# Byte offsets of weights and inputs in SBUF, and the order of three product passes, in a four-layer kernel

### Which function is being tuned?

```python
def peer_ffn(h, w_q, sub_keys, u, v):
    q = (h @ w_q).astype(f32).reshape(bsz, s, PEER_HEADS, 2, PEER_DKEY // 2)
    ...
    def one_chunk(args):
        hc, ec, gc = args
        act = jax.nn.gelu(jnp.einsum('td,ted->te', hc, u[ec]).astype(f32), approximate=False)
        return jnp.einsum('te,ted->td', (gc * act).astype(v.dtype), v[ec])

def second_block(...):
    ...
        hn = rmsnorm_2(h, ln_mlp[i])
        h = h + jnp.square(jax.nn.relu(hn @ mlp_w1[i])) @ mlp_w2[i]
```

### What was edited?

The unused buffers get other lengths and some places in shared buffers other starts, so that operands begin at other byte offsets within 128 bytes. The offsets below follow from the lengths in the code.

| operand | before | after |
|---|---|---|
| low parts of weights and of expert blocks | 0 | 0 |
| high parts of weights, in `high` | 32 | 0 |
| high parts of weights, and token products, in `hot` | 96 | 0 |
| high parts of expert blocks | 32 | 0 |
| high parts of inputs in `uvr` and `consts` | 0 | 96 |
| low parts of inputs, in `ht` | 64 | 32 |
| inputs kept in `rest` (last product of a layer, branches) | 0 | 0 |

In the products written as three passes the second and the third change places: low weights with the high input now come before high weights with the low input.

```diff
-        sb("phase_of_low", 16)
+        sb("phase_of_low", 8)
         ht, ht_r = two_views("ht", DC * T)
         sb("phase_of_high", 24)
-        high, high_r = two_views("high", 2 * D + 24)
-        sb("phase_of_hot", 24)
+        high, high_r = two_views("high", 2 * D)
         hot, hot_r = two_views("hot", 2 * 2 * GRP * P)
-        sb("phase_of_consts", 8)
+        sb("phase_of_consts", 24)
         consts, consts_r = two_views("consts_sb", sum(CONST_COLS.values()))
...
                             mm(out, wh, x_high[:, k, :], start=st, stop=False)
-                            mm(out, wh, x_low[:, k, :], start=False, stop=False)
-                            m = mm(out, wl, x_high[:, k, :], start=False, stop=en)
+                            mm(out, wl, x_high[:, k, :], start=False, stop=False)
+                            m = mm(out, wh, x_low[:, k, :], start=False, stop=en)
...
                                 mm(out, x_high[:, k, tok], w_high[:, k, cols], start=(k == 0), stop=False)
-                                mm(out, x_high[:, k, tok], w_low[:, k, cols], start=False, stop=False)
-                                m = mm(out, x_low[:, k, tok], w_high[:, k, cols], start=False, stop=(k == kc - 1))
+                                mm(out, x_low[:, k, tok], w_high[:, k, cols], start=False, stop=False)
+                                m = mm(out, x_high[:, k, tok], w_low[:, k, cols], start=False, stop=(k == kc - 1))
...
-            z.h_high = parts(uvr_r[:, 6144:8192])
+            z.h_high = parts(uvr_r[:, 6168:8216])
...
-        HIGH_PHASE = ((0, 0, 8),) * DEPTH
+        HIGH_PHASE = ((0, 0, 0),) * DEPTH
...
             mm(out, w_high, x_high, start=start, stop=False, **kw)
-            mm(out, w_high, x_low, start=False, stop=False, **kw)
-            return mm(out, w_low, x_high, start=False, stop=stop, **kw)
+            mm(out, w_low, x_high, start=False, stop=False, **kw)
+            return mm(out, w_high, x_low, start=False, stop=stop, **kw)
...
-            z.h_high = parts(uvr_r[:, 4096:4096 + DC * T])
-            z.relu = [parts(uvr[:, 6144 + i * 512:6144 + (i + 1) * 512]) for i in range(2)]
-            z.act = [parts(uvr[:, 7168 + i * 512:7168 + (i + 1) * 512]) for i in range(2)]
+            z.h_high = parts(uvr_r[:, 4120:4120 + DC * T])
+            z.relu = [parts(uvr[:, 6176 + i * 512:6176 + (i + 1) * 512]) for i in range(2)]
+            z.act = [parts(uvr[:, 7200 + i * 512:7200 + (i + 1) * 512]) for i in range(2)]
```

More of the change, by code:

```diff
@@ L2572, in second_places @@
             z, r = Z(), Scratch(True)
-            r.more = 6144
+            r.more = 6176
             z.sq, z.rs6 = r.mat(8), r.mat(6)
@@ L2601, in second_places @@
             u_at = pad_at + 12 * 258
-            z.u0, z.u12 = parts(at(u_at, 1024)), parts(uvr[:, 6144:8192])
+            z.u0, z.u12 = parts(at(u_at, 1024)), parts(uvr[:, 6176:8224])
             z.u = [z.u0[:, c, :] for c in range(4)] + [z.u12[:, c, :] for c in range(8)]
@@ L2634, in second_places @@
             z.mix_high, z.mix_low = split_at_(base + 3072, 2048), split_at_(base + 5120, 2048)
-            z.mn, z.mn_low = parts(uvr[:, 6144:8192]), parts(uvr_r[:, 6144:8192])
-            z.mn_high, z.mem_rs = split_at_(SCR_N - 2048, 2048), z.rs6[:, 5:6, :]
-            assert base + 7168 <= SCR_N - 2048
+            z.mn, z.mn_low = parts(uvr[:, 6184:8232]), parts(uvr_r[:, 6184:8232])
+            z.mn_high, z.mem_rs = split_at_(SCR_N - 2056, 2048), z.rs6[:, 5:6, :]
+            assert base + 7168 <= SCR_N - 2056
             back(after_norm)
```

### What did one profiled run look like?

How to read it: one execution, slowest core, us unless ns; L and a number is a source line. 1 busy time by engine, 2 the same in 40 slices (tenths; PEclk the granted TensorE clock), 3 DMA queues, 4 the chain that set the end, 5 groups by cost and what they waited for, 6 DMA issues and landing times.

```text
span 3390.2 us, 56032 instructions
## 1 busy us (share of the span) xinstructions
PE 3271.2 (96%) x23252; PEld 3013.6 (89%) x23252; DVE 2116.7 (62%) x3187; ACT 1768.7 (52%) x2691; POOL 635.6 (19%) x260
## 2 busy tenths in 40 slices
PE   6999999999999889999999999999999999999999
PEld 6888999998888889999988886989999979899998
DVE  7755956657776557946655556575655456755554
ACT  4534556654454545566654555455455445555462
POOL 0001986650000006976620000000000000000000
PEclk9979999999999999999999999999999999999999
DMA  7533554458887424544455654433434733244355
GB/s 258 174 126 118 185 174 141 143 185 277 274 271 243 162 100 151 184 156 141 142 196 189 196 189 149 149 104 131 175 143 159 190 124 105 88 175 174 118 181 137
DMA packets 265519, 565.82 MB, mean 167 GB/s; under 512 B 15470, under 2 KB 94002, under 8 KB 264498
## 3 DMA queue, kind: packets, MB, share of 16 engines
q1 hardware_dynamic: 265268, 562.25, 50.1%
HBM read 561.16 MB, written 1.05 MB: 166 GB/s over the span
## 4 chain that ended last, share of the span: by engine, by line
PE 85%; DVE 7%; ACT 3%; DMA 2%; POOL 2%; issue 1%; DVEq 0%; ACTq 0%; SPq 0%
PE ps L405 8%; PE ps L407 8%; PE ps L406 7%; PE ps L2099 7%; PE ps L2100 7%; PE ps L2101 7%; PE ps L2184 7%; PE ps L2183 7%; PE ps L2185 7%; PE ps L2149 3%; PE ps L435 3%; POOL uvr_split L2506 2%; DVE ring_split L504 2%; PE ps L437 2%; PE ps L561 1%
## 5 line engine op out<-in xcount | busy, mean ns | idle before, releaser
L2506 POOL TENSOR_TENSOR uvr_split<-uvr,high_split 128x1024 fp32r<-128x1024 f32 x172 | 424.4, 2471 | 1012.4 <-ACT high_split L2230 1012.4
L2101 PE MATMUL ps<-consts_sb_split,uvr_split 128*128 128x256 f32 x2048 | 570.5, 279 | 0.0
L2230 ACT ACTIVATE high_split<-uvr 128x1024 fp32r<-128x1024 f32 x342 | 361.3, 1057 | 240.8 <-PE ps L2185 192.0
L407 PE MATMUL ps<-uvr_split,ring_split 128*128 128x256 f32 x1680 | 476.2, 283 | 0.0
L504 DVE TENSOR_TENSOR ring_split<-big,high_split 128x2048 fp32r<-128x2048 f32 x111 | 251.8, 2268 | 250.9 <-ACT high_split L496 250.0
L2100 PE MATMUL ps<-ht_split,high_split 128*128 128x256 f32 x1440 | 406.1, 282 | 0.0
L504 DVE TENSOR_TENSOR ring_split<-big,hot_split 128x2048 fp32r<-128x2048 f32 (+2 forms) x111 | 248.6, 2240 | 250.0 <-ACT hot_split L496 249.4
L2184 PE MATMUL ps<-uvr_split,hot_split 128*128 128x512 f32 x1024 | 403.4, 394 | 0.0
L2099 PE MATMUL ps<-consts_sb_split,high_split 128*128 128x256 f32 x1376 | 395.5, 287 | 2.8 <-ACT big L547 1.6
L2101 PEld LDWEIGHTS ps<-consts_sb_split,uvr_split 128*128 128x128 f32 x2048 | 385.5, 188 | 0.0
L547 ACT ACTIVATE big<-ps 128x512 f32<-128x512 f32 (+2 forms) x225 | 130.5, 580 | 360.3 <-PE ps L407 237.3
(11 more groups left out here) (498 smaller groups left out, 8371.4 us busy)
## 6 DMA issues: line engine op xcount, KB each, us to landing
uvr<-peer_uv SPq DMA_DIRECT2D x512, 512.0 KB, 3.8
big<-mlp_w SPq DMA_DIRECT2D x32, 2048.0 KB
big<-w_in SPq DMA_DIRECT2D x26, 2048.0 KB
uvr<-mod_w SPq DMA_DIRECT2D x62, 512.0 KB, 6.3
big<-peer_w_q SPq DMA_DIRECT2D x8, 2048.0 KB
big<-hy_w_in SPq DMA_DIRECT2D x6, 2048.0 KB
big<-mod_w SPq DMA_DIRECT2D x18, 512.0 KB, 5.0
big<-mod_w SPq DMA_DIRECT2D x8, 1024.0 KB
```

Source lines behind the costliest of these rows:

```text
L407: m = mm(out, wl, x_high[:, k, :], start=False, stop=en)
L2101: return mm(out, w_low, x_high, start=False, stop=stop, **kw)
L2506: GE.tensor_tensor(expert_low(L, j), expert(L, j), expert_high(L, j).bitcast(F32), ALU.subtract)\
```

### How long did it take before?

| | us |
|---|---|
| median of 3 runs | 3390.44 (3389.11 to 3402.34) |
| the profiled execution, its time | 3391.95 |
| the profiled execution, its span | 3390.2 |
| TensorE matmul busy | 3271.2 (96%) |
| TensorE weight load busy | 3013.6 (89%) |
| VectorE busy | 2116.7 (62%) |
| ScalarE busy | 1768.7 (52%) |
| GpSimd busy | 635.6 (19%) |

### What was expected?

The prediction took TensorE to set the time, busy nearly throughout both expert stages. Input moves and pass order counted 0, equal offsets in the output stage +2 of a possible +10 us: 3392 us, 8 times in 10 between 3335 and 3412.

### Did it help?

Run time stayed within half a per cent, up by 0.39%.

| | before | after |
|---|---|---|
| median of 11 runs each, us | 3392.11 (3388.84 to 3402.34) | 3407.84 (3401.74 to 3415.88) |
| ratio after/before, 95% interval | | 1.0039 (1.0027 to 1.0052) |
| the profiled execution, its time, us | 3391.95 | 3403.12 |
| its span, us | 3390.2 | 3401.3 |

The kernel is 0.4% slower: 15.7 us between the medians, 11.2 us between the two profiled executions.

A forecast was written before the change was run, and what follows sets the result against it.

The forecast's parts named there:

- the sum: Whole kernel: the expected total change, +2 us, from the output stage's equal offsets, most of whose estimated +10 us was left out.
- only the spacing of matmuls could move the time: TensorE: number, sizes and waits of instructions stay and other engines' copies are hidden, so only matmul spacing can act.
- three-pass products cost alike at offset differences of 32, 64 and 96: Linears and expert stage: 0.1178 and 0.1175 us a matmul, so moving inputs to 96 and 32 costs 0.
- exchanging the passes costs nothing: Three-pass products: swapping the second and third pass leaves their count and shape, so it adds no time.
- equal offsets in the output stage: Output stage, weights and blocks all at 0: 3.3 ns more in each of 3072 matmuls, +10 us if it fully shows.
- the discount: Output stage: most likely only part of the +10 us for equal offsets shows, so +2 us was counted.
- the sign that equal offsets are dear: Last product's seven pairs, input and low weights both at 0: 0.350 us each against 0.347, an estimated 3.3 ns more.
- The strongest way to the other side: Some 17,000 short matmuls: collisions removed everywhere, 2.5 ns less each, 42 us less, about 3350 us; faster by over 0.5%: 0.32.

### Why the prediction held in its number and failed in a step

The main cause of the measured outcome is the distance between the starts of following matmuls, which changes by up to 1.8% in a single pass, and by 1.0% in a triple of passes, with where the operands begin within 128 bytes and with the order of the passes. Means over the matmuls of the traces before and after give +7.2 us in the first expert stage, +6.1 us in the output stage (the second expert stage) and +1.7 us in the MLP's paired product. The linear products come out at +0.1. That is 15.1 us, where the medians differ by 15.7 us.

The prediction gave 3392 us, between 3335 and 3412, and held a time within 0.5% of before for the likeliest. It measured 3407.84 us, 0.4% more. The range held, but the sum had +2 us for +15.7, and that the outcome stayed within 0.5% is in part luck: the interval of the ratio ends at 1.0052.

- The prediction said that only the spacing of matmuls could move the time, since waits and counts stay. That held: TensorE's idle time is 119.0 us before and 118.8 after, its busy time grew by 11.3 us, the span by 11.1.
- It said that three-pass products cost alike at offset differences of 32, 64 and 96, and put 0 for them. This step failed. In the first expert stage a triple of passes went from 353.4 to 356.9 ns. The evidence was nine triples of one linear and one window of the expert stage, 117.8 and 117.5 ns a matmul, which agree within 0.3%; the step at issue was 1%, and the new places were not among what it had measured. In the linears 0 was right by accident: with only the low inputs put back at 64, they were 9.0 us faster than before the change, and the new place of the low inputs took back the same.
- It said that exchanging the passes costs nothing. Alone the new order is 1.0004 (0.9990 to 1.0017), so nothing that can be measured in the time. In the changed kernel the old order gave 1.0016 (0.9998 to 1.0033) against 1.0039 (1.0027 to 1.0052), which overlap; by the mean distances the order costs 6.2 us there, 5.4 of them in the linears, and 3.5 us in the kernel before. By these means order and offsets act on each other.
- It said that equal offsets in the output stage would cost 10 us, and counted only 2 of them. The size was near, 6.1 us, so the discount was the error in that term; but the reason fell. With the products put back at 96, and so at another offset than the blocks, the output stage lost 13.3 us instead of 6.1. And the sign that equal offsets are dear came from seven pairs at 350 ns, set against ten matmuls of the output stage at 229 ns, all with blocks in `uvr` (by these rows 3.2 ns more, not 3.3, which leaves the 10 us). All pairs of the kernel before average 348.6 ns, no more than the mean matmul of the output stage (691.4 / 3 = 230.5) and the mean one of the linears (354.7 / 3 = 118.2) together. Equal offsets also stood in the triples that it called alike: before, the low weights and the high input both began at 0, and in the first expert stage this pass averaged 116.7 ns, less than the two others (118.2 and 118.5). The pairs' own +1.7 us, whose high weights moved too, the sum left out.
- The strongest way to the other side, a gain on all short matmuls, didn't come as a whole. A part of it is there: 1.1 ns per matmul in the linears, once the low inputs are at 64.

What in the change is shown to carry the loss: putting the low inputs alone back at 64 brought the changed kernel to 0.9989 (0.9972 to 1.0006) of the time before, by the distances 5.8 us of it in the first expert stage and 9.1 us in the linears, while the output stage stayed slow. Putting the output stage's blocks alone back at 32 gave 2.9 us of that stage's 6.1. These parts aren't additive prices: the kernel before with its low inputs alone moved to 32 took 1.0002 (0.9988 to 1.0016) of its time. What stays open is the mechanism. No run shows which reads meet, whether what the other engines write at the same time plays a part in the output stage, or why a place is dear with one partner and cheap with another; neither the difference of the two offsets nor one offset by itself explains the output stage's four kernels, with products at 96 or 0 and blocks at 32 or 0 (triples of 691.4, 694.5, 697.3 and, with products at 96 and blocks at 0, 704.3 ns).

### What carries over to other kernels?

When a change can only move the spacing of a dense stream of instructions, read that spacing as a mean over all of them, stage by stage: here 1 ns on a matmul is 0.9% and decides the outcome, while a dozen rows of a timeline agree to 0.3% and hide it. Offsets of operands are best tried one at a time and stage by stage, since their effects don't add up: a total near 0 in the linears was +9.1 and -9.0 us. A run's time is too coarse for it: eleven runs of the changed kernel spread over 14 us, with the mean granted clock going from 0.984 in the shortest to 0.980 in the longest.

### What did the runs show of the hardware that was not expected?

Where a matmul's operands begin is visible in its rate, at full granted clock and with no wait: in the output stage, 512 columns, from 230.0 ns in the third pass before (blocks at 32, products at 96) to 238.0 ns with the blocks alone moved to 0. The Trainium skill, page "SBUF — State Buffer", section "Operand start alignment", calls its rule on starts one of legality, not speed, and says that its runs timed nothing; these runs time it for TensorE. The Trainium skill, page "TensorE: Matmul & The Clock Gate", section "Wait — 56ns, not 53.3ns?", gives 215.7 ns from start to start for 512 columns in a warm stream back to back. The distances here are longer, 230 to 238 ns by the operands' places, with this kernel's format and a weight load before every matmul; for this kernel the measurement decides, and no run shows which of the two makes the difference.

That the offset within 128 bytes is the whole of it is not shown. At the same offsets the third pass with products at 96 and blocks at 0 took 240.1 ns with the block in `high` and 233.9 with the block in `uvr`.

The distances repeat closely where the operands' places are the same: the first expert stage's triple took 356.9 ns in the changed kernel, 356.9 in the one that differs from it in the products' place alone, and 356.7 in the one that differs in the output stage's blocks.
